# First weight pair of a sublayer in buffers of its own, memory copies ahead of the weight splits, and the queries' norm in the third tile

**Profile.** One profiled execution on the slowest core, in us unless ns is written; L12 is line 12 of the kernel. 1 busy time (PEld: TensorE's weight loads), 2 busy tenths in 40 slices (PEclk: granted clock), 3 DMA queues, 4 the chain that ended last, 5 costly groups with the idle time before them and its releaser, 6 DMA issues.

```text
span 2613.0 us, 47248 instructions
## 1 busy us (share of the span) xinstructions
PE 2518.0 (96%) x19325; PEld 2411.1 (92%) x19325; DVE 1209.7 (46%) x2059; ACT 912.9 (35%) x1650; POOL 23.9 (1%) x55
## 2 busy tenths in 40 slices
PE   7999999999899999999999999999998999999998
PEld 6999999997598899999999999999966978999998
DVE  4444325436747654442264443253466666444323
ACT  4222223225745532222242222242256545222221
POOL 1000000000000000000000000000000000000000
PEclk9999999999999999999999999999999999999999
DMA  5323323333033122333223333233311311332321
GB/s 182 89 87 88 98 84 103 104 108 98 19 96 105 41 82 87 88 96 91 72 73 88 88 88 95 85 103 116 115 66 49 114 49 57 89 88 88 97 84 64
DMA packets 384734, 229.81 MB, mean 88 GB/s; under 512 B 6892, under 2 KB 371454, under 8 KB 384608
## 3 DMA queue, kind: packets, MB, share of 16 engines
q1 hardware_dynamic: 379040, 206.66, 26.7%
q0 software_dynamic: 4368, 16.92, 1.9%
q10 hardware_dynamic: 1200, 4.46, 0.5%
HBM read 214.46 MB, written 18.79 MB: 89 GB/s over the span
## 4 chain that ended last, share of the span: by engine, by line
PE 88%; DVE 7%; ACT 2%; issue 2%; DMA 1%; DVEq 0%; SPq 0%; ACTq 0%
PE psum L671 76%; PE psum L646 4%; PE psum L982 3%; PE psum L1014 2%; DVE u_lo L1513 1%; PE psum L724 1%; DVE x L1556 1%; PE psum L684 1%; DVE w_lo L1518 1%; ACT w_hi L1187 1%; PE psum L996 1%; DVE y_mix L1553 1%; DMA w_raw<-in_w_ffn_gu 0%; DVE y_ffn L1553 0%; DMA w_raw<-in_w_cq 0%
## 5 line engine op out<-in xcount | busy, mean ns | idle before, releaser
L671 PE MATMUL psum<-u_hi,w_hi 128*128 128x272 f32 x3840 | 813.7, 291 | 19.4 <-DVE w_lo L1518 6.4
L671 PE MATMUL psum<-u_lo,w_hi 128*128 128x272 f32 x3840 | 806.4, 289 | 0.0
L1187 ACT ACTIVATE w_hi<-w_raw 128x1024 fp32r<-128x1024 f32 (+1 forms) x336 | 376.6, 1122 | 1081.4 <-PE psum L671 1035.5
L671 PEld LDWEIGHTS psum<-u_hi,w_hi 128*128 128x128 f32 x3840 | 610.3, 189 | 25.2 <-ACT w_hi L1187 7.4
L671 PEld LDWEIGHTS psum<-u_lo,w_hi 128*128 128x128 f32 x3840 | 608.0, 189 | 0.0
L1518 DVE TENSOR_TENSOR w_lo<-w_raw,w_hi 128x1024 fp32r<-128x1024 f32 (+1 forms) x336 | 436.5, 1300 | 309.2 <-ACT w_hi L1187 308.4
L671 PE MATMUL psum<-u_hi,w_lo 128*128 128x272 f32 x3840 | 558.9, 289 | 0.0
L671 PEld LDWEIGHTS psum<-u_hi,w_lo 128*128 128x128 f32 x3840 | 512.8, 189 | 0.0
L671 PE MATMUL psum<-h_hi,w_hi 128*128 128x272 f32 x1408 | 301.3, 289 | 0.0
L671 PE MATMUL psum<-h_lo,w_hi 128*128 128x272 f32 x1408 | 300.7, 289 | 0.0
L671 PEld LDWEIGHTS psum<-h_hi,w_hi 128*128 128x128 f32 x1408 | 227.5, 189 | 0.0
(11 more groups left out here) (242 smaller groups left out, 2179.7 us busy)
## 6 DMA issues: line engine op xcount, KB each, us to landing
w_raw<-in_w_ffn_gu SPq DMA_DIRECT2D x176, 512.0 KB, 3.8
w_raw<-in_w_ffn_dn SPq DMA_DIRECT2D x64, 704.0 KB, 4.5
w_raw<-in_w_in SPq DMA_DIRECT2D x48, 512.0 KB, 3.8
w_raw<-in_w_out SPq DMA_DIRECT2D x16, 512.0 KB, 3.7
w_raw<-in_w_ckv SPq DMA_DIRECT2D x16, 512.0 KB, 3.6
bias_tab_dram<-bias_rev_dram POOLq DMA_DIRECT2D x1, 5120.0 KB, 21.9
out<-k_nat POOLq DMA_DIRECT2D x4, 1024.0 KB, 5.1
out<-v_nat POOLq DMA_DIRECT2D x4, 1024.0 KB, 5.7
```

The costliest lines, as they stand in the source:

```text
L671: pe_last[0] = pe.matmul(psum[:, bank + part, 0:c1 - c0], weight[:, slot, b * 128:(b + 1) * 128], xs[:, c0:c1], start=start, stop=stop)
L1187: return act.activation(out, src, ACT.Copy, scale=scale)
```

**Starting point.**

- Time, median of three runs: 2611.45 us
- Profiled execution, its time / its span: 2614.76 us / 2613.0 us
- TensorE busy: 2518.0 us (96%)
- VectorE busy: 1209.7 us (46%)
- ScalarE busy: 912.9 us (35%)
- Chain that ended last: PE 88%, DVE 7%, ACT 2%, issue 2%, DMA 1%
- TensorE busy in 424 to 470 us (feed-forward to input projection): 43.12 of 46.00 us
- TensorE busy in 770 to 836 us (memory to queries): 60.02 of 66.00 us
- TensorE busy in 868 to 935 us (cross-attention to feed-forward): 60.25 of 67.00 us

**Task.**

```python
x = x + 0.5 * rmsnorm(swiglu(rmsnorm(x, g[0]), w_ffn_gu[l, 0], w_ffn_dn[l, 0]), g[1])
u = rmsnorm(x, g[2])
qa, ka, va, qb, kb, vb = split(u @ w_in[l], 6)        # 1024 -> 3072
mix = concat(band_attention(qa, ka, va), diff_attention(qb, kb, vb)) @ w_out[l]
x = x + rmsnorm(mix, g[3])
mk, mv = split(rmsnorm(mem, mem_g[l]) @ w_ckv[l], 2)  # 256 memory tokens
qc = rmsnorm(x, g[4]) @ w_cq[l]                       # 4 heads x 128
x = x + rmsnorm(cross_attend(qc, mk, mv) @ w_co[l], g[5])
x = x + 0.5 * rmsnorm(swiglu(rmsnorm(x, g[6]), w_ffn_gu[l, 1], w_ffn_dn[l, 1]), g[7])
```

**Change tried.** The first weight pair of the input projection and of the second and later feed-forwards gets buffers of its own, `first_hi` and `first_lo`, placed over gate, up, the memory behind them, and `r_pre` with `sumx`. Their splits move ahead of the update of half A. As `first_lo[1]` lies over `sumx`, `sum_x` now waits until the first pair is done; the cache loads wait one pair longer too. The order of the first pair's sweeps changes. The memory values' last copy goes ahead of the two query weight splits. The query norm moves from in front of the third tile into it.

```diff
+    first_hi = [place(f"first_hi{i}", [128, 1024], F32R, offset=gate_at + 8192 * i) for i in range(2)]
+    first_lo = [place("first_lo0", [128, 1024], F32R, offset=gate_at + 4096),
+                place("first_lo1", [128, 1024], F32R, offset=r_pre_at)]
...
-            sp.wait_ge(chunk_done, (l * PAIRS + AT_IN) * 2)
+            sp.wait_ge(chunk_done, (l * PAIRS + AT_IN) * 2 + 2)
...
+            def weights(slot, low, k):
+                if norm_late:
+                    return (first_hi, first_lo)[low][slot][:, k * 128:(k + 1) * 128]
+                return (w_hi, w_lo)[low][:, slot, k * 128:(k + 1) * 128]
...
                 norm_late()
-                sweep(0, 0, w_hi, 0, range(4, 6))
-                sweep(0, 0, w_lo, 0, range(4, 6))
+                sweep(0, 0, 0, 0, range(4, KD))
+                spread_late()
+                sweep(0, 0, 1, 0, range(4, KD))
                 pe.wait_ge(w_hi_ready, 2 * pair + 2)
-                sweep(1, 0, w_hi, 0, range(6))
-                sweep(0, 0, w_hi, 0, range(6, KD))
-                sweep(0, 0, w_lo, 0, range(6, KD))
-                sweep(1, 0, w_hi, 0, range(6, KD))
-                spread_late()
+                sweep(1, 0, 0, 0)
...
                 for slot in range(2):
-                    for half in range(2):
-                        mm = sweep(slot, half, w_hi, 1, last=True)
-                    mm.then_inc(chunk_done, 1)
+                    sweep(slot, 0, 0, 1, last=True)
+                for slot in range(2):
+                    sweep(slot, 1, 0, 1, last=True).then_inc(chunk_done, 1)
...
             first_chunks(base + AT_CQ, q, second=CQ_BANK[1])
-            norm_x(q, 6)
             def spreads(k):
-                if k == 3:
+                if k == 5:
+                    norm_x(q, 6)
+                if k == 7:
                     spread_x(q, 0, 6)
                     spread_x(q, 1, 7)
...
+        def cut_first_hi(pair, slot):
+            act.wait_ge(w_loaded[slot], 16 * (pair + 1))
+            act.wait_ge(rev_stored, 16)
+            copy(first_hi[slot][:, :], w_blocks(w_raw, slot, 8)).then_inc(w_hi_ready, 1)
+        def cut_second_hi(pair, slot):
+            act.wait_ge(w_loaded[slot], 16 * (pair + 1))
+            act.wait_ge(chunk_done, 2 * (pair - 2) + slot + 1)
+            copy(w_blocks(w_hi, slot, 8), w_blocks(w_raw, slot, 8)).then_inc(w_hi_ready, 1)
...
             for k in range(KD):
                 high(q, 1, k, gain)
+            cut_second_hi(pair + 1, 0)
+            cut_second_hi(pair + 1, 1)
             for p in range(4):
                 square_x(q, 1, p)
-            cut_hi(pair + 1, 0)
-            cut_hi(pair + 1, 1)
...
+            if more:
+                cut_first_hi(after, 0)
             act.wait_ge(half_done, n + 1)
             keep_y(y_ffn, l, st, 7, post, 2)
+            if more:
+                cut_first_hi(after, 1)
             root_of_y(l, st, 0)
...
             if more:
-                cut_hi(after, 0)
-                early_half(q + 1, gain, keep_late, lambda: root_of_y(l, st, 1), lambda: cut_hi(after, 1))
+                early_half(q + 1, gain, 6, keep_late, lambda: root_of_y(l, st, 1))
...
             for m in range(KD + 2):
-                if m < KD:
+                if m < 6:
                     cut_hi(base + AT_CKV + m // 2 + 1, m % 2)
                 if 1 <= m <= KD:
                     keep_memory(m - 1)
+                if m in (6, 7):
+                    cut_hi(base + AT_CKV + m // 2 + 1, m % 2)
...
         def late_sums(q, pair):
+            cut_lo(pair + 1, 0)
             fold_x(q, 0)
-            cut_lo(pair + 1, 0)
+            if q:
+                dve.wait_ge(chunk_done, 2 * pair + 2)
             sum_x(q, 0)
...
+            if more:
+                cut_first_lo(after, 0)
             add_y(l, st, 7)
             recip_y(l, st, 0)
-            def between(p):
-                if p == 1 and more:
-                    cut_lo(after, 0)
-                if p == 2:
+            if more:
+                cut_first_lo(after, 1)
+            def later(k):
+                if k == 2:
                     add_y(l, st, 8)
-            def later():
-                if more:
-                    cut_lo(after, 1)
-                recip_y(l, st, 1)
+                if k == 4:
+                    recip_y(l, st, 1)
...
             def memory_between(m):
-                memory_cut(m)
-                memory_copy(m + 1)
+                if m < 6:
+                    memory_cut(m)
+                    memory_copy(m + 1)
+                elif m == 7:
+                    memory_copy(7)
+                    memory_cut(6)
+                    memory_cut(7)
...
             for p in range(4, 8):
                 add_y(l, 2, p)
+                if p == 5:
+                    cut_first_lo(crossed + 2, 0)
             recip_y(l, 2, 0)
+            cut_first_lo(crossed + 2, 1)
...
             def between(p):
                 if p == 0:
                     add_y(l, 2, 8)
                     add_y(l, 2, 9)
-                if p == 1:
-                    cut_lo(crossed + 2, 0)
                 if p == 2:
                     add_y(l, 2, 10)
                     add_y(l, 2, 11)
-            def later():
-                cut_lo(crossed + 2, 1)
-                recip_y(l, 2, 1)
+            def later(k):
+                if k == 2:
+                    recip_y(l, 2, 1)
```

More of the change, by code:

```diff
@@ L269, in build @@
     h_lo = place("h_lo", [128, KF, T], F32R)
+    gate_at = at[0]
     gate = place("gate", [128, 2, T])
@@ L628, in _ @@
             store_values(l, 1, *v_outs[1])
-            pool.wait_ge(kv_nat, l * 8 + 4)
+            pool.wait_ge(kv_nat, l * 8 + 8)
             settled(pool)
             pool.dma_start(fl(p_mem_k)[l].rearrange("(k p) n -> p k n", p=128), mk_nat[:, :, :]).then_inc(mem_stored, 16)
-            pool.wait_ge(kv_nat, l * 8 + 8)
             settled(pool)
@@ L723, in one @@
                 pe.wait_ge((u_hi_ready, u_lo_ready)[part], 16 * q + 8 * half + k + 1)
-                mm = pe.matmul(psum[:, (0, second)[slot] + half, 0:H], weight[:, slot, k * 128:(k + 1) * 128],
+                mm = pe.matmul(psum[:, (0, second)[slot] + half, 0:H], weights(slot, weight, k),
                                u[:, k, half * H:half * H + H], start=(slot, half) in fresh, stop=last and k == KD - 1)
@@ L735, in first_chunks @@
             if norm_late:
-                sweep(0, 0, w_hi, 0, range(4))
+                sweep(0, 0, 0, 0, range(4))
                 pe.wait_ge(w_lo_ready, 2 * pair + 1)
-                sweep(0, 0, w_lo, 0, range(4))
+                sweep(0, 0, 1, 0, range(4))
                 norm_late()
-                sweep(0, 0, w_hi, 0, range(4, 6))
-                sweep(0, 0, w_lo, 0, range(4, 6))
+                sweep(0, 0, 0, 0, range(4, KD))
+                spread_late()
+                sweep(0, 0, 1, 0, range(4, KD))
@@ L742, in first_chunks @@
                 pe.wait_ge(w_hi_ready, 2 * pair + 2)
-                sweep(1, 0, w_hi, 0, range(6))
-                sweep(0, 0, w_hi, 0, range(6, KD))
-                sweep(0, 0, w_lo, 0, range(6, KD))
-                sweep(1, 0, w_hi, 0, range(6, KD))
-                spread_late()
+                sweep(1, 0, 0, 0)
                 pe.wait_ge(w_lo_ready, 2 * pair + 2)
-                sweep(1, 0, w_lo, 0)
-                sweep(0, 0, w_hi, 1, last=True)
-                sweep(1, 0, w_hi, 1, last=True)
+                sweep(1, 0, 1, 0)
@@ L752, in first_chunks @@
+                sweep(0, 0, 0, 1, last=True)
+                sweep(1, 0, 0, 1, last=True)
                 for k in range(KD):
                     for slot in range(2):
-                        one(slot, 1, w_hi, 0, k)
-                        one(slot, 1, w_lo, 0, k)
+                        one(slot, 1, 0, 0, k)
+                        one(slot, 1, 1, 0, k)
                 for slot in range(2):
-                    sweep(slot, 1, w_hi, 1, last=True).then_inc(chunk_done, 1)
+                    sweep(slot, 1, 0, 1, last=True).then_inc(chunk_done, 1)
@@ L758, in first_chunks @@
             else:
-                sweep(0, 0, w_hi, 0)
+                sweep(0, 0, 0, 0)
                 pe.wait_ge(w_lo_ready, 2 * pair + 1)
-                sweep(0, 0, w_lo, 0)
+                sweep(0, 0, 1, 0)
                 pe.wait_ge(w_hi_ready, 2 * pair + 2)
-                sweep(1, 0, w_hi, 0)
+                sweep(1, 0, 0, 0)
                 pe.wait_ge(w_lo_ready, 2 * pair + 2)
-                sweep(1, 0, w_lo, 0)
+                sweep(1, 0, 1, 0)
                 for slot in range(2):
-                    sweep(slot, 1, w_hi, 0)
-                    sweep(slot, 1, w_lo, 0)
+                    sweep(slot, 1, 0, 0)
+                    sweep(slot, 1, 1, 0)
@@ L1240, in warm, with early_half @@
             act.activation(warmed[:, :], eps[:, :], function).then_inc(warm_done, 1)
-        def early_half(q, gain, keep_late, root_late, cut_second):
-            for k in range(4):
```

(50 more changed lines are left out.)

**Predicted.** TensorE runs gapless in the feed-forward loops and waits at the seams for VectorE's chain. Gains of 10.2, 4.9 and 13.2 us, together 28, less about 8, gave 2591.5 us, range 2583 to 2601.

**Outcome.** The kernel now needs 1.1% less time.

| | before | after |
|---|---|---|
| Time, median of four runs | 2611.45 us | 2584.73 us (2582.50 to 2584.96) |
| Ratio, with its 95% interval | | 0.9893 (0.9880 to 0.9905) |
| Span of the profiled execution | 2613.0 us | 2583.1 us |
| Chain that ended last | PE 88%, DVE 7% | PE 91%, DVE 5% |

A forecast was written before the change was run, and what follows sets the result against it.

The forecast's parts named there:

- The splits cost 3.4 us at each of three seams behind a feed-forward: 10.2 us.: After each feed-forward: splitting both weight tiles early, in own buffers, takes 3.4 us off each of three seams, 10.2 us.
- They cost 2.4 us at each of two seams behind cross-attention: 4.9 us.: After cross-attention: two splits of 1.22 us leave VectorE's chain, 2.4 us at each of two seams, 4.9 us.
- The query norm's wait of 2.48 us takes 2 us of slow clock with it.: Memory to queries: norm inside third tile hides most of the 2.48 us wait; 18 products, 4.29 us, fall to 2.3.
- The last memory copy, held behind a weight split, makes TensorE wait 2.12 us, and copying first hides it.: Between memory and queries: copying before the weight split hides most of TensorE's 2.12 us wait for the last memory copy.
- About 8 us come off the sum of 28 us.: Over all seams: about 8 us deducted from 28 for the second query tile's split, third tile's scale and cache loads.
- The second query tile's split was to stay where the load puts it.: Query tiles, part of the 8 us deduction: the second tile's split and the update behind it stay where the load puts them.
- The third tile's scale was to come just late.: Query tiles, part of the 8 us deduction: the third tile's scale is ready just after it is needed.
- The cache loads were to delay the next weights.: Behind the first pair, part of the 8 us deduction: cache loads, issued later, land beside the next weights.
- The other side, 2618 us: Projection pairs: cache loads delay the third, the norm's later sums stall the sweep; layers lose, 2618 us; slower 0.03.

**Why the prediction was right, and where it was wrong.**

The main cause of the measured gain is VectorE's chain at five seams: the two weight splits of the next sublayer's first pair no longer stand inside the update of x. With only these splits put back the kernel took 2598.87 us (2592.66 to 2600.74), against 2584.73 us with the whole change and 2611.45 us before: 14.1 of 26.7 us. The second cause is the query norm inside the third tile: with it put back in front, and VectorE's split of the second query pair behind the sums of x again, the kernel took 2593.92 us, 9.2 us. The order of the memory copies and the later store of the memory keys, put back together, gave 2588.62 us, 3.9 us, not clear of noise. The three add up to 27.2 of 26.7 us, each known to a few us; the new order of TensorE's sweeps was not run alone, and within that noise no part of the gain is left for it.

- *The splits cost 3.4 us at each of three seams behind a feed-forward: 10.2 us.* Right. VectorE's chain there became 3.4 us shorter (22.6 to 19.2 us), and the seams gained 3.1, 4.8 and 3.9 us, 11.8 us in all. With VectorE's splits alone put back (ScalarE's high parts stayed early) these seams were 1.2, 2.7 and 3.7 us longer.
- *They cost 2.4 us at each of two seams behind cross-attention: 4.9 us.* The mechanism was right; the size held in layer 1 (2.3 us) and not in layer 2 (1.0 us). TensorE still waits there for the second and the fourth step of x (1.07 and 0.76 us), and its clock fell behind those waits: in layer 2 the granted clock was 0.50 for 6.0 us, where before it was 0.56 for 3.5 us. The 84 products of the first pair took 11.82 and 13.01 us, against 10.58 us at full clock at the seam between the layers.
- *The query norm's wait of 2.48 us takes 2 us of slow clock with it.* Right, and shown: with the norm back in front TensorE waited 2.9 us, the granted clock behind the wait was 0.56 in layer 1 and 0.50 in layer 2, and 18 products took 3.89 and 4.29 us and not 2.27. The stretch from memory to queries lengthened by 4.4 and 5.3 us. But the sum left out the norm's own 12 products: before, they ran at a granted clock of 0.53 and 0.59 and took 2.62 and 2.36 us, and now they take 1.23 us. That is 2.5 us more in the two layers. The granted clock (PEclk) before, in the norm's products and the 18 behind them, layer 1:

```profile
core 0: us, PE busy (x) PEld busy (x) DVE busy (x) ACT busy (x) POOL busy (x), PEclk, DMA share, GB/s
819.66:822.28 2.62, 2.62 (x13) 2.62 (x13) 2.21 (x2) 0.00 (x0) 0.00 (x0) 0.53 0.12 15
822.28:826.57 4.29, 4.29 (x20) 4.29 (x20) 0.19 (x1) 0.27 (x1) 0.00 (x0) 0.50 0.76 235
```

- *The last memory copy, held behind a weight split, makes TensorE wait 2.12 us, and copying first hides it.* Layer 1's wait fell to 0.52 us, but layer 2's, 1.72 us before, only to 1.30 us (0.44 us with the splits put back and 1.04 us with the norm put back, which leave this place as changed). And the cause named was one of two. A line of the change that the prediction passed over, and that is not among the diff's lines printed above, delays the store of the memory keys (512 KB): GpSimd's wait before it went from `kv_nat, l * 8 + 4` to `l * 8 + 8`. Before, GpSimd issued the store at 795.30 us, just ahead of the query weights' load at 795.91 us, and that load took 5.6 us (GpSimd's timeline, then the chain that ended last):

```profile
795.30 0.75 POOL L631 DMA_DIRECT2D out<-mk_nat  x1 [188.90 <-ACT mk_nat L1187]
...
795.91 5.62 DMA w_raw<-in_w_cq
```

In the kernels with the store late the load took 3.8 to 4.5 us. Either part is enough by itself: with the copy first and the store early TensorE waited 0.3 and 0.7 us, with the old order and the store late 1.0 and 0.9 us, at a cost of 0.3 us at most. The early store and the old order together brought back 2.3 and 3.1 us of waiting.

- *About 8 us come off the sum of 28 us.* This is the step that failed. The terms add up to 28.3 us, and the seven seams gained 27.9 us, so in net nothing came off. That the two come so close is luck in part: the seams behind the feed-forwards gave 1.6 us more than their term and those behind cross-attention 1.6 us less, and the norm's slow products, 2.5 us, made up for what the copy did not give.
  - The second query tile's split was to stay where the load puts it. In layer 2 it nearly did: counted from the first memory product, ScalarE's second query split starts 28.6 us in (27.7 and 28.2 us in the kernels with the splits and the norm put back), against 28.2 us before, and VectorE's low parts of x start 32.3 us in, against 32.1 us, so there copying first gained nothing in this trace. In layer 1, where the load landed in 3.9 us and not in 5.6, the split starts 27.5 us in (797.79 - 770.26) and not 28.7 us (804.16 - 775.42), and the low parts come 1.5 us earlier. Of the 2 x 2.12 us that the copy was to bring, about 1.5 us came by this reading, so this deduction was right for some 2 to 3 us (an estimate).
  - The third tile's scale was to come just late. In the trace after TensorE runs from the third into the fourth query tile without a gap.
  - The cache loads were to delay the next weights. In layer 1 they do run beside the end of the seam before the input projection (the DMA share is 1.03 in 456 to 460 us), and ScalarE waits 0.55 us for a projection weight, but TensorE has no wait for weights there. Its wait for the sums of x is 0.90 us, against 0.78 us before.
- *The other side, 2618 us: the cache loads delay the third projection pair, and the sums of x, which now wait for the first pair, stall the sweep.* It did not come about: as just said, TensorE had no wait for weights there, and its wait for the sums grew by 0.1 us.

On shared DMA engines the Trainium skill's page "DMA: Bandwidth & Descriptors" (Queues, rings and completion order) says that each engine takes turns among the queues that have work for it. The loads here fit that: 3.8 to 4.5 us with the store out of the way, 5.1 to 6.5 us beside it.

**What to carry to other kernels.**

A wait of TensorE costs more than its own length when the clock falls behind it: here 2.9 us of waiting brought 1.6 and 2.0 us of slow products. So look at the granted clock of the stretch after a wait before pricing it, and count every instruction in that stretch. Work that an engine does inside a serial chain, but whose inputs are ready earlier, can be worth buffers of its own: here 3.4 us came off VectorE's chain behind a feed-forward, the splits with the waits in front of them. And when a transfer ends a wait, look for the other transfers issued at the same moment: here moving a store that nobody waits for kept TensorE's wait as short as reordering the engines did, and only without both did it come back in full. Read every layer, too: a term taken from one layer and doubled hid that the other had less to gain by it.

**What the runs showed of the hardware.**

The clock makes the same instructions at the same seam last differently from one kernel's trace to another's. The seam between the layers, which the query norm does not touch, took 40.16 us in the changed kernel and 41.73 us in the one with the norm put back in front. Its 84 products took 10.58 and 12.12 us, the second with the granted clock at 0.66 over 5 us. The granted clock by stretches, in the kernel with the norm in front:

```profile
core 0: us, PE busy (x) PEld busy (x) DVE busy (x) ACT busy (x) POOL busy (x), PEclk, DMA share, GB/s
1296.00:1301.00 5.00, 4.57 (x34) 3.98 (x33) 4.54 (x12) 2.70 (x8) 0.00 (x0) 1.00 0.02 3
1301.00:1306.00 5.00, 5.00 (x29) 5.00 (x30) 4.67 (x8) 3.93 (x9) 0.00 (x0) 0.66 0.00 0
1306.00:1311.00 5.00, 5.00 (x42) 5.00 (x42) 4.93 (x11) 4.55 (x8) 0.00 (x0) 1.00 0.00 0
```

And in the changed kernel behind the second cross-attention, where the seam gained only 1.0 us:

```profile
core 0: us, PE busy (x) PEld busy (x) DVE busy (x) ACT busy (x) POOL busy (x), PEclk, DMA share, GB/s
2150.10:2156.20 6.10, 3.72 (x22) 2.64 (x20) 5.76 (x11) 4.45 (x12) 0.00 (x0) 0.98 0.05 16
2156.20:2162.20 6.00, 6.00 (x26) 5.81 (x27) 5.90 (x13) 3.79 (x8) 0.00 (x0) 0.50 0.01 3
2162.20:2168.30 6.10, 6.10 (x49) 6.10 (x48) 6.03 (x12) 5.20 (x10) 0.00 (x0) 0.96 0.00 0
```

TensorE was busy for 3.72 of 6.10 us, and in the 6 us behind it ran at the lower level, 1.2 GHz (a granted clock of 0.50): 26 products where the next stretch has 49. So single seams in one trace are known to about 1.5 us here (an estimate from the 40.16 and 41.73 us), and the 11.8 us that five seams lost with the splits put back hold some of this too: in that kernel, the 84 products between the layers also took 12.12 us. The medians of the timed runs, 14.1 us apart, carry the verdict.

The Trainium skill's page "TensorE: Matmul & The Clock Gate" (Part 1: The HAM clock gate) says that a throttled clock is the resting state and activity releases it. These rows agree: the fall stands behind stretches with idle time (0.43 of 5.00 us and 2.38 of 6.10 us), and full clock returns while TensorE is busy.
